# S5 parameter transfers and discretisation moved into the sample attention of a hybrid decoder step

### What is the reference?

```python
def s5_scan(u, h0, lam_re, lam_im, log_dt, b_re, b_im, c_re, c_im, d_skip):
    ...
    lam = lax.complex(lam_re.astype(f32), lam_im.astype(f32))
    dt = jnp.exp(log_dt.astype(f32))[:, None]
    lam_dt = lam * dt
    lam_bar = jnp.exp(lam_dt)
    b_bar = ((lam_bar - 1.0) / lam)[:, :, None] * lax.complex(b_re.astype(f32), b_im.astype(f32))
    bu = jnp.einsum('gnp,btgp->btgn', b_bar, uf.astype(jnp.complex64))
    a = jnp.broadcast_to(lam_bar, bu.shape)
    _, h = lax.associative_scan(_linear_combine, (a, bu), axis=1)
    ...
    y = jnp.einsum('gpn,btgn->btgp', c, h).real + d_skip.astype(f32) * uf
```

### What was edited?

`s5_powers` and `s5_powers_act` hold the code that stood at the head of `s5_run`, as generators that VectorE and ScalarE take one piece of in each step from the 20th on (`S5_AT` is 20). SyncE's parameter transfers become a generator as well, advanced once in each step from the 4th on. The tiles involved live through both stages. In `s5_run` ScalarE copies the turned-round powers (`pr`) first.

```diff
+def s5_powers_act(nc, act, f):
+    A, S, w, rot = nc.scalar, f["S"], f["w"], f["rot"]
+    act.wait_ge(f["s_lam"], 16 * 6)
+    A.activation(w[:, 0], f["ldt"][:], ACT.Exp).then_inc(S["act"], 1)
+    yield
+    act.wait_ge(S["arg"], 1)
+    A.activation(w[:, 2], w[:, 1], ACT.Exp).then_inc(S["act"], 1)
+    yield
+    act.wait_ge(S["arg"], 2)
+    A.activation(rot[:, 1], w[:, 4], ACT.Sin).then_inc(S["act"], 1)
+    A.activation(w[:, 5], w[:, 4], ACT.Sin, scale=0.5).then_inc(S["act"], 1)
+    yield
+
+def s5_powers(nc, dve, f):
...
+    dve.wait_ge(S["act"], 1)
+    V.tensor_tensor(w[:, 1], lam[:, 0], w[:, 0], ALU.mult).then_inc(S["arg"], 1)
...
+    yield
+    dve.wait_ge(S["arg"], 2)
+    link(V.tensor_scalar(e8[:, 0], w[:, 4], 1.0 / turn, None, ALU.mult))
...
+    yield
+    link(V.tensor_tensor(w[:, 9], lam[:, 0], lam[:, 0], ALU.mult))
...
+    yield
+    dve.wait_ge(S["act"], 4)
...
+    while n < CH:
+        cmul(pw[:, 0, n + 1:2 * n + 1], pw[:, 1, n + 1:2 * n + 1], pw[:, 0, 1:n + 1], pw[:, 1, 1:n + 1],
...
+        n *= 2
+        yield
+    link(V.tensor_scalar(w[:, 8], pw[:, 0, 1], -1.0, None, ALU.add))
+    cmul(w[:, 0], w[:, 1], w[:, 8], pw[:, 1, 1], w[:, 9], w[:, 10], u[0][:, 0:NPAIR], u[1][:, 0:NPAIR])
+    yield
...
+    dve.wait_ge(f["s_b"], 16 * 4)
+    cmul(bb[:, 0], bb[:, 1], b_in[:, 0], b_in[:, 1], fr[0], fr[1],
...
+    yield

 def mla_sample(nc, a, d, c, act_t, f):
...
+    S5_AT = NN - 12
...
         def s5_loads(sp):
             for r in range(2):
...
                 sp.dma_start(f["ldt"][rows], ...).then_inc(f["s_lam"], 16)
+                yield
             for r in range(2):
                 for i, key in enumerate(("s5_b_re", "s5_b_im")):
                     sp.dma_start(f["b"][rows, i], ...).then_inc(f["s_b"], 16)
+                    yield
             for i, key in enumerate(("s5_c_re", "s5_c_im")):
                 for k in range(NPAIR):
                     sp.dma_start(f["c"][...], ...).then_inc(f["s_c"], 16)
+                    if k % 2:
+                        yield
...
+            yield
...
+                later = s5_loads(sp)
                 for m in range(1, NN):
...
-                s5_loads(sp)
+                    if m >= NSG:
+                        next(later, None)
+                for _ in later:
+                    pass
...
             def _(act):
+                powers = s5_powers_act(nc, act, s5f)
                 for m in steps:
...
                         late(m + AHEAD)
+                    if S5_AT - 1 <= m <= S5_AT + 1:
+                        next(powers)
...
             def _(dve):
+                powers = s5_powers(nc, dve, s5f)
                 for m in steps:
                     b, h = divmod(m, NSG)
+                    if m >= S5_AT:
+                        next(powers, None)
...
 def s5_run(nc, a, d, c, act_t, f):
...
             def _(act):
-                act.wait_ge(f["s_lam"], 16 * 6)
...
-                A.activation(w[:, 11], rot[:, 1], ACT.Copy).then_inc(S["rot"], 1)
+                for i in range(2):
+                    for j in range(CH):
+                        A.activation(pr[:, i, j], pw[:, i, CH - 1 - j], ACT.Copy).then_inc(S["pr"], 1)
                 A.activation(toep[:], ...).then_inc(S["zero"], 1)
...
             def _(dve):
-                dve.wait_ge(S["act"], 1)
...
                 dve.wait_ge(S["cT"], 1)
                 V.tensor_copy(cT.rearrange("p i k q -> p (i k q)"), bank[:, 1, :]).then_inc(S["cTd"], 1)
-                link(V.tensor_tensor(w[:, 9], lam[:, 0], lam[:, 0], ALU.mult))
...
-                cmul(link, V, bb[:, 0], bb[:, 1], b_in[:, 0], b_in[:, 1], fr[0], fr[1], t1[:, :, 0, :], t2[:, :, 0, :])
```

More of the change, by code:

```diff
@@ new lines, in s5_powers, with cmul @@
+def s5_powers(nc, dve, f):
+    V, S = nc.vector, f["S"]
+    link = Chain(dve, S["dv"])
+    lam, b_in, w, rot, pw, bb, e8 = (f[k] for k in ("lam", "b", "w", "rot", "pw", "bb", "e8"))
+    u = [f["tmp"][:, i] for i in range(2)]
+    def cmul(o_re, o_im, a_re, a_im, b_re, b_im, u1, u2):
+        link(V.tensor_tensor(u1, a_re, b_re, ALU.mult))
+        link(V.tensor_tensor(u2, a_im, b_im, ALU.mult))
+        link(V.tensor_tensor(o_re, u1, u2, ALU.subtract))
+        link(V.tensor_tensor(u1, a_re, b_im, ALU.mult))
+        link(V.tensor_tensor(u2, a_im, b_re, ALU.mult))
+        link(V.tensor_tensor(o_im, u1, u2, ALU.add))
+    dve.wait_ge(S["act"], 1)
+    V.tensor_tensor(w[:, 1], lam[:, 0], w[:, 0], ALU.mult).then_inc(S["arg"], 1)
+    turn = 6.283185307179586
+    hi = 6.28125
+    magic = 12582912.0
+    link(V.tensor_tensor(w[:, 3], lam[:, 1], w[:, 0], ALU.mult))
+    link(V.tensor_scalar(w[:, 6], w[:, 3], 1.0 / turn, None, ALU.mult))
+    link(V.tensor_scalar(w[:, 6], w[:, 6], magic, magic, ALU.add, ALU.subtract))
+    link(V.scalar_tensor_tensor(out=w[:, 3], in0=w[:, 6], scalar=-hi, in1=w[:, 3], op0=ALU.mult, op1=ALU.add))
+    link(V.scalar_tensor_tensor(out=w[:, 3], in0=w[:, 6], scalar=-(turn - hi), in1=w[:, 3], op0=ALU.mult, op1=ALU.add))
+    V.tensor_scalar(w[:, 4], w[:, 3], 3.1415925, -3.1415925, ALU.min, ALU.max).then_inc(S["arg"], 1)
+    yield
+    dve.wait_ge(S["arg"], 2)
+    link(V.tensor_scalar(e8[:, 0], w[:, 4], 1.0 / turn, None, ALU.mult))
+    link(V.tensor_scalar(e8[:, 0], e8[:, 0], 192.0, 192.0, ALU.add, ALU.subtract))
+    link(V.scalar_tensor_tensor(out=e8[:, 1], in0=e8[:, 0], scalar=-hi, in1=w[:, 4], op0=ALU.mult, op1=ALU.add))
+    link(V.scalar_tensor_tensor(out=e8[:, 1], in0=e8[:, 0], scalar=-(turn - hi), in1=e8[:, 1], op0=ALU.mult, op1=ALU.add))
+    link(V.tensor_scalar(e8[:, 0], e8[:, 0], float(CH), None, ALU.mult))
+    link(V.tensor_scalar(e8[:, 2], e8[:, 0], magic, magic, ALU.add, ALU.subtract))
+    link(V.tensor_tensor(e8[:, 0], e8[:, 0], e8[:, 2], ALU.subtract))
+    link(V.scalar_tensor_tensor(out=e8[:, 3], in0=e8[:, 1], scalar=CH / turn, in1=e8[:, 0], op0=ALU.mult, op1=ALU.add))
+    yield
+    link(V.tensor_tensor(w[:, 9], lam[:, 0], lam[:, 0], ALU.mult))
+    link(V.tensor_tensor(w[:, 6], lam[:, 1], lam[:, 1], ALU.mult))
+    link(V.tensor_tensor(w[:, 9], w[:, 9], w[:, 6], ALU.add))
+    link(V.reciprocal(w[:, 7], w[:, 9]))
+    link(V.tensor_tensor(w[:, 9], lam[:, 0], w[:, 7], ALU.mult))
+    link(V.scalar_tensor_tensor(out=w[:, 10], in0=lam[:, 1], scalar=-1.0, in1=w[:, 7], op0=ALU.mult, op1=ALU.mult))
+    link(V.memset(pw[:, 0, 0], 1.0))
+    link(V.memset(pw[:, 1, 0], 0.0))
+    yield
+    dve.wait_ge(S["act"], 4)
+    link(V.tensor_tensor(w[:, 6], w[:, 5], w[:, 5], ALU.mult))
+    link(V.tensor_scalar(rot[:, 0], w[:, 6], -2.0, 1.0, ALU.mult, ALU.add))
+    for i in range(2):
+        link(V.tensor_tensor(pw[:, i, 1], rot[:, i], w[:, 2], ALU.mult))
+    n = 1
+    while n < CH:
+        cmul(pw[:, 0, n + 1:2 * n + 1], pw[:, 1, n + 1:2 * n + 1], pw[:, 0, 1:n + 1], pw[:, 1, 1:n + 1],
+             pw[:, 0, n:n + 1].broadcast_to((P, n, NPAIR)), pw[:, 1, n:n + 1].broadcast_to((P, n, NPAIR)),
+             u[0][:, 0:n * NPAIR].rearrange("p (n k) -> p n k", n=n), u[1][:, 0:n * NPAIR].rearrange("p (n k) -> p n k", n=n))
+        n *= 2
[3 more added lines that the diff above has]
+    yield
+    fr = [w[:, i].unsqueeze(2).broadcast_to((P, NPAIR, SC)) for i in range(2)]
+    dve.wait_ge(f["s_b"], 16 * 4)
+    cmul(bb[:, 0], bb[:, 1], b_in[:, 0], b_in[:, 1], fr[0], fr[1],
+         u[0].rearrange("p (k q) -> p k q", q=SC), u[1].rearrange("p (k q) -> p k q", q=SC))
+    yield
@@ L817, in mla_sample @@
     AHEAD = 2
+    S5_AT = NN - 12
+    s5f = dict(f)
     with ExitStack() as ctx:
@@ L853, in mla_sample @@
         wv = sb("ms_wv", [P, 2, MW])
+        s5f["tmp"] = sb("ms_s5_tmp", [P, 2, NPAIR * SC])
         s_w = cleared(nc, ctx, "ms_s_w")
@@ L1269, in _ @@
                         tail_turned(b - 1)
+                for _ in powers:
+                    pass
                 f = ring.full(dve, S, "oa")
@@ L1280, in s5_run @@
     LO = P - DT * SC
-    lam, ldt, b_in, c_in, dskip, steps = (f[k] for k in ("lam", "ldt", "b", "c", "d", "steps"))
+    c_in, dskip, steps, w, pw, bb, e8 = (f[k] for k in ("c", "d", "steps", "w", "pw", "bb", "e8"))
     with ExitStack() as ctx:
@@ L1289, in s5_run @@
         toep = sb("s5_toep", [P, SG, P])
[L1290 to L1293, removed]
         t1 = sb("s5_t1", [P, NPAIR, CH + 1, SC])
@@ L1298, in s5_run @@
         e = sb("s5_e", [P, 2, NPAIR, NCH])
-        e8 = sb("s5_e8", [P, 4, NPAIR])
         decay1 = sb("s5_decay", [P, HK, NCH])
@@ L1324, in s5_run @@
         st_p = dd[:].rearrange("q g p -> q (g p)")[:, 0:2 * P].rearrange("q (n c) -> q n c", c=2)
-        names = ["turns", "sin", "sq", "args", "u0", "u1", "us", "in", "act", "arg", "rot", "pw", "pr", "cT", "cTd", "h0t", "h0", "zero", "e", "xb", "out", "k", "ke", "kern", "toep",
+        names = ["turns", "sin", "sq", "args", "u0", "u1", "us", "in", "pr", "cT", "cTd", "h0t", "h0", "zero", "e", "xb", "out", "k", "ke", "kern", "toep",
```

(15 more changed lines are left out.)

### What does the profiler show before the change?

How to read it: one execution, slowest core, us unless ns; L and a number is a source line. 1 busy time by engine, 2 the same in 40 slices (tenths; PEclk the granted TensorE clock), 3 DMA queues, 4 the chain that set the end, 5 groups by cost and what they waited for, 6 DMA issues and landing times. The chain is left out here.

```text
span 2804.3 us, 72576 instructions
## 1 busy us (share of the span) xinstructions
PE 2394.0 (85%) x27446; PEld 1593.5 (57%) x27446; DVE 1241.4 (44%) x3427; ACT 798.1 (28%) x1660; POOL 160.4 (6%) x312
## 2 busy tenths in 40 slices
PE   6999888889999455998999965666989999999998
PEld 3556455556666253444545665655666666666644
DVE  2122254545455492211101034545666667677634
ACT  1011244433333221001111000003655555555500
POOL 0000000001111010000000000000111111111000
PEclk9999999989999767998999967889999999999999
DMA  5000200047777505116010558874254343433132
GB/s 189 26 18 14 74 1 1 1 142 231 222 220 216 73 15 161 45 56 232 35 54 27 146 177 269 269 221 115 87 166 114 117 130 108 123 115 107 65 120 81
DMA packets 313030, 321.39 MB, mean 115 GB/s; under 512 B 72571, under 2 KB 290091, under 8 KB 312364
## 3 DMA queue, kind: packets, MB, share of 16 engines
q1 hardware_dynamic: 252172, 257.01, 30.4%
q10 hardware_dynamic: 60512, 59.73, 7.1%
HBM read 289.59 MB, written 30.27 MB: 114 GB/s over the span
## 5 line engine op out<-in xcount | busy, mean ns | idle before, releaser
L2253 PE MATMUL bank<-cm_room 64*64 64x80 f32 (+1 forms) x6656 | 156.8, 258 | 86.8 <-issue 74.5
L2253 PEld LDWEIGHTS bank<-cm_room 64*64 64x64 f32 x6656 | 147.4, 157 | 95.2 <-issue 90.7
L2055 PE MATMUL bank<-cm_room 128*128 128x512 f32 (+1 forms) x512 | 200.1, 552 | 0.0
L321 PE MATMUL bank<-ev_hT,ev_w 128*128 128x384 f32 (+1 forms) x576 | 177.9, 469 | 6.1 <-ACT zaT L258 6.1
L2346 DVE COPY cm_room<-cm_room 128x512 f32<-128x512 f32 x256 | 120.5, 596 | 121.1 <-DMA cm_room<-cache_nsa_kv 69.0
L2677 PEld LDWEIGHTS bank<-va,np_pT 128*64 128x64 f32 x4224 | 133.0, 139 | 64.5 <-issue 61.0
L967 PE MATMUL bank<-ident,ms_pg 128*128 128x128 f32 x1024 | 131.1, 281 | 31.0 <-DMA ms_pg<-cache_mla 23.6
L2654 PE MATMUL bank<-kT,np_q 64*128 64x512 f32 (+3 forms) x768 | 147.2, 500 | 10.9 <-DMA np_q<-qT_scratch 9.1
L2055 PEld LDWEIGHTS bank<-cm_room 128*128 128x128 f32 x512 | 97.5, 191 | 99.4 <-issue 90.6
L321 PEld LDWEIGHTS bank<-ev_hT,ev_w 128*128 128x128 f32 x576 | 110.5, 194 | 66.7 <-ACT zaT L258 6.5
L2677 PE MATMUL bank<-va,np_pT 128*64 128x65 f32 x4224 | 146.3, 226 | 0.1
(11 more groups left out here) (531 smaller groups left out, 3969.9 us busy)
## 6 DMA issues: line engine op xcount, KB each, us to landing
pages_room<-cache_nsa_kv SPq DMA_DIRECT2D x512, 128.0 KB, 2.3
ms_pg<-cache_mla SPq DMA_DIRECT2D x388, 144.0 KB, 2.8
cm_room<-cache_nsa_kv ACTq DMA_DIRECT2D x272, 128.0 KB, 3.8
cm_room<-cache_nsa_kv SPq DMA_DIRECT2D x240, 128.0 KB, 3.9
ms_pg<-cache_mla ACTq DMA_DIRECT2D x124, 144.0 KB, 2.9
ev_w<-w_in_even SPq DMA_DIRECT2D x8, 768.0 KB, 11.2
cm_room<-w_in_odd SPq DMA_DIRECT2D x24, 256.0 KB, 6.4
ev_x<-x_prompt SPq DMA_DIRECT2D x8, 512.0 KB, 7.2
```

What stands on the lines that cost most here:

```text
L321: t = nc.tensor.matmul(bank[:, f, :widths[x3]], w[:, k, col:col + P], hT[:, x3 % 2, k, :widths[x3]], start=k == 0, stop=k == KD - 1)
L2055: t = nc.tensor.matmul(bank[:n, f, 0:hi - lo], hT[:, i // 3 % 2, k, at:at + n], wt[:, k, lo:hi], start=k == 0, stop=k == KD - 1)
L2253: t = nc.tensor.matmul(out(blk)[kind * HD:(kind + 1) * HD], phi[blk * BLK:(blk + 1) * BLK, kind, x, :], rows(kind, blk, x), start=x == 0, ...
```

### What were the times without the change?

| what | us |
|---|---|
| median of 3 runs | 2812.53 |
| lowest, highest | 2803.53, 2821.51 |
| the profiled execution, its own time | 2806.16 |
| its span | 2804.3 |
| TensorE busy in the span | 2394.0 |
| VectorE busy | 1241.4 |
| ScalarE busy | 798.1 |
| GpSimd busy | 160.4 |

### What was predicted before the run?

The prediction took TensorE to bound the sample attention; an ideal gain of 27 us, less 4 us on TensorE and 6 us for parameter transfers, gave net 17 us: 2795 us, range 2780 to 2812.

### Did it help?

Change in run time: +0.31%.

The changed kernel takes 2820.81 us (20 runs, 2815.17 to 2826.97) beside 2814.02 us for the one before (20 runs): ratio 1.0031, interval 1.0020 to 1.0042. It is 6.8 us slower, where 17 us less were forecast. Each trace is of one execution: the one before, 2806.16 us, lies low among its runs (2803.47 to 2822.86) and the one after high, so lengths from two traces can differ by several us more or less than the medians do.

A forecast was written before the change was run, and what follows sets the result against it.

The forecast's parts named there:

- the border: Where the sample attention meets S5, from its last VectorE copy to S5's first large product: ideal gain 27 us.
- The start of S5 moves up by 12.3 us: End of the sample attention: with parameter transfers issued earlier it closes on its VectorE copy, S5 begins about 12.3 us earlier.
- 14.7 us of small VectorE operations leave its head: Head of S5: powers and scaled input matrix go; transposes and a copy, about 2.2 us, remain; about 14.7 us leave.
- TensorE limits the attention: Sample attention: TensorE is the limit, 142.97 of 150 us busy at granted clock 0.98; VectorE works 78.01 us.
- Four page buffers hide part of the two bursts of one-number pieces: SyncE's queue in the attention: three one-number transfers in each burst, up to 20 us each, partly hidden; 6 us lost.
- The pieces on VectorE, and ScalarE's change of table, cost 4 us: Sample attention: 16 us of VectorE pieces fit idle time; waiting for ScalarE and its table changes cost TensorE 4 us.
- The way to a slower kernel: Sample attention: both bursts, 40 us together, starve TensorE of pages nearly in full; 13 us above before, about 2826 us.

### Why was the prediction wrong?

The main cause: in the sample attention SyncE's instruction stream is full, so the parameter transfers placed between its page transfers delayed the pages, and the attention grew by 40.1 us (366.4 to 406.5 in the traces; some 33 us by the medians), more than the 26 to 27 us won at the border. Before the change SyncE was at work for 208.0 of 215.1 us in twenty steps; the transfers added there cost a steady 23.4 of the 40.1 us, and those of one-number pieces another 11.6. With those transfers taken out from between the pages, and all the rest of the change kept, the kernel took 2783.52 us, ratio 0.9912 to the one before, instead of 1.0031.

- *The start of S5 moves up by 12.3 us, and 14.7 us of small VectorE operations leave its head.* This held: from the attention's last copy to S5's first large product were 32.2 us before and 5.0 after, 27.3 us less, and 26.0 us of them reached the next stage.
- *TensorE limits the attention.* This was half the truth, and the root of the miss. It was busy 142.97 of 150 us, but SyncE needed on average 3.9 us to read twelve page numbers and 6.4 us to give out twelve pages, 10.3 us of a mean step of 10.75. Issuing instructions are not counted as busy, so no busy row showed it; the gaps and durations in SyncE's own timeline did.
- *Four page buffers hide part of the two bursts of one-number pieces, up to 20 us each; 6 us lost.* This term failed: 40.1 us were lost in the traced execution. The larger part was not in the sum at all: the other parameter transfers, those of the input and output matrices, stood at nothing, and 36 of them made each step 1.17 us longer, 23.4 us over twenty steps, where two take 0.9 us to give out. Four buffers cannot make up for a longer step that recurs. The bursts added 11.6 us in four steps. Their issue was overrated: the 6.73 us was the longest of six transfers that took 14.7 us together before, and 6.0 us in the changed kernel.
- *The pieces on VectorE, and ScalarE's change of table, cost 4 us.* Nothing here speaks against it: with no parameter transfer between the pages the attention took 2.4 us longer than before, in one execution of each, which is too little to size the term.
- *The way to a slower kernel: the two bursts starve TensorE for 40 us.* The total was near by luck, the mechanism was not: the bursts were 11.6 of the 40.1 us.

That the steady pace is SyncE's time and not the traffic is shown from two sides. Three more page-number reads a step in the kernel before, which transfer no byte more, made it 41.8 us slower (2851.76 us). The same transfers given out by ScalarE made the changed kernel 2795.61 us, and the steady pace was that of before (215.8 us for twenty steps, 215.1 before). Nor is it the computation: with the transfers spread over the steps and the computation left in S5 the attention took 404.2 us and the kernel 2841.92. The Trainium skill, "DMA: Bandwidth & Descriptors", section "Issuing engines are not separate DMA queues", says that starting transfers from several engines saves only the sequencer's time to start them. The runs agree that it saves that time; here moving the transfers was worth some 21 us (14.3 us below the kernel before in place of 6.8 above it).

The bursts of one-number pieces, the six transfers of lambda and step size, are another matter. With ScalarE giving them out they still cost 15.1 us in four steps, ScalarE standing 4.65 and 4.80 us on two of them. SyncE gave out no parameter transfer there, and its pages were held up too: one page issue took 4.61 us (median before 0.33), pages landed up to 14.2 us after their issue (before at most 5.1 in twenty steps), and for 8 us the DMA engines were busy 0.07 of the time. So the one-number pieces hold up the pages in the transfers themselves, whichever engine gives them out. How the 11.6 us of the changed kernel divide between SyncE's issue time and this, and what the DMA engines waited for, was not separated. The same page of the Trainium skill, section "Rules for kernel authors", says that a strided last dimension becomes one descriptor per element. The transfers of lambda and step size have that form. The traces agree as far as packets show it: giving all parameter transfers to ScalarE moved 12608 packets of together 0.62 MB to its queue (60512 to 73120), 7360 of them of four bytes.

Two smaller things stay open: why the page issues took longer in the changed kernel (12.6 us in twenty steps, and 14.6 with the three further reads), and what made the attention's end, behind SyncE's last transfer of new rows, 5.1 us longer (84.7 to 89.8).

### What carries over to other kernels?

Before giving an issuing engine more to do in a loop, add up its instruction time in one step of that loop, page-number reads included, and compare it with the step: where the two are within a few per cent, as here (208.0 of 215.1 us), added instructions lengthen the step, and buffers do not hide it: three more reads a step, 1.45 us, lengthened it by 1.9 us. Put small one-time transfers into a stage where that engine is idle, or behind the last transfer of the loop, as far as their consumers allow; for transfers of one-number pieces another issuing engine is not enough, since they held up the pages from ScalarE as well. Judge a move that shortens a border by what it adds to the stage that it moves into, and test the two halves apart: the border was worth 26 to 27 us here, and the place of the transfers decided the sign.

### What did the hardware show that was not expected?

Reading page numbers into SyncE's registers costs well over half of what giving out the pages costs: 78.7 us beside 127.3 us for twelve pages of 144 KB in each of twenty steps. In the trace a read is one load, 0.75 us in the median, and then about 0.25 us for each number, so three further numbers in a load of their own cost 1.45 us. A transfer's issue is not of fixed length either: the same twelve page issues took 6.06 us in a quiet step and 10.21 us right behind the one-number pieces. And a few thousand four-byte pieces in one engine's queue delayed the pages of the other engine's queue: SyncE's pages landed up to 14.2 us after their issue while ScalarE gave out the pieces, with the DMA engines busy 0.07 of the time for 8 us.
